# Norms folded into their neighbours in four stages of a hybrid decoder layer, and one block of hidden tiles kept on chip

## The edit

Five functions change, and the order of rows in one weight.

*Delta chunks.* The norm matmuls, the big square and the copy of the sums go. PE transposes the raw k of the next chunk behind slot 10 and the raw q behind the product with the state, ahead of slot 11; ACT squares each head's 128 columns out of the bank with an accumulator, four behind slot 10 and four behind slot 11:

```diff
-            def square(c):
-                act.wait_ge(raw_loaded, c * 16 + 16)
-                act.activation(squares[:, :, :], raw[:, 0:8, :], ACT.Square).then_inc(squared, 1)
+            def square(c, n, first=False):
+                if not first:
+                    act.wait_ge(roots_done, c)
+                act.wait_ge(kq_raw_turned, 2 * c + n + 1)
+                for h in range(4 * n, 4 * n + 4):
+                    m = act.activation(squares[:, h, :], col(bank(n), h % 4), ACT.Square, accum_out=ss[:, h:h + 1])
+                m.then_inc(squared, 1)
...
-            def norms(c):
-                pe.wait_ge(squared, c + 1)
-                for i in range(8):
-                    m = pe.matmul(bank(3)[:, 2 * i:2 * i + 2], squares[:, (4 + i) % 8, :], ones[:, 0:2], start=True, stop=True)
+            def turn_raw(c, n):
+                pe.wait_ge(raw_loaded, c * 16 + 16)
+                for h in range(HEADS):
+                    m = pe.transpose(col(bank(n), h), raw[:, 4 - 4 * n + h, :], ident)
+                m.then_inc(kq_raw_turned, 1)
...
                 slot(c, par, 10)
                 if more:
-                    pe.wait_ge(ss_kept, c + 2)
+                    turn_raw(c + 1, 0)
...
+                if more:
+                    turn_raw(c + 1, 1)
                 slot(c, par, 11)
```

```diff
+            def evacuate(b, par, j):
+                act.wait_ge(prod_done, b * KD + (j + 1))
+                act.activation(out[:, par, j, :], prod_ps[:, j % 7, 0:TB], ACT.Copy)
+                if j >= 3:
+                    act.wait_ge(sums_done, b * (KD - 1) + (j - 2))
+                act.activation(sq[:, j % 2, :] if j else acc[:, :], prod_ps[:, j % 7, 0:TB], ACT.Square).then_inc(bank_read, 1)
...
+            def block_work(b, par, first=False, last=False):
+                if not first:
+                    root(b - 1)
+                if not last:
+                    split_mix(b + 1, 1 - par)
...
-                    if not first and j == 2:
-                        mean(2 * b - 2)
-                    if not first and j == 7:
-                        mean(2 * b - 1)
+                    if not first and j == 1:
+                        mean(b - 1)
...
+            def block_work(b, par, first):
+                for j in range(1, KD):
+                    if not first and j == 1:
+                        invert(b - 1)
+                    add_square(b, j)
+                    if not first and j in (1, 2):
+                        scale(b - 1, 1 - par, j - 1)
+                    if not first and j in (3, 4):
+                        add_x(b - 1, 1 - par, j - 3)
...
+            for b in range(NB):
+                if b < NB - 2:
+                    load_mix(b + 2)
+                for half in range(2):
+                    sp.wait_ge(x1_done, 2 * b + half + 1)
+                    sp.dma_start(t["x1"][b][:, HALVES[half], :], x[:, HALVES[half], :]).then_inc(stored, 16)
+                if b < NB - 1:
+                    load_x(b + 1)
```

*Gate and up.* The stage reads x1 in half blocks through a ring and is written as the input stage is, with the gain in the split and the mean matmuls behind the first two column tiles of each block. DVE multiplies both banks by rstd; silu works on chip, and a third DVE operation multiplies:

```diff
+            def normed(row, b, bank, count):
+                dve.wait_ge(prod_done, count)
+                dve.tensor_tensor(row[:, block_cols(b)], ps[:, bank, 0:TB], rstd[:, block_cols(b)], ALU.mult).then_inc(evacuated, 1)
+            def gated(b, into, up_count, gate_count):
+                dve.wait_ge(evacuated, up_count)
+                dve.wait_ge(gates_done, gate_count)
+                dve.tensor_tensor(into, act_row[:, block_cols(b)], gate[:, block_cols(b)], ALU.mult).then_inc(acts_done, 1)
...
+            def hidden_tile(j, keep):
+                for b in range(NB):
+                    dve.wait_ge(acts_done, j * NB + (b + 1 - NB))
+                    normed(gate, b, b, j * (2 * NB) + (b + 1))
+                dve.wait_ge(stored, j * 16)
+                for b in range(NB):
+                    normed(act_row, b, b, j * (2 * NB) + (NB + b + 1))
+                    into = kept[:, bass.ds(j - 1, 1), :].rearrange("p o t -> p (o t)") if keep and b == 0 else act_row[:, block_cols(b)]
+                    gated(b, into, j * (2 * NB) + (NB + b + 1), j * NB + (b + 1))
...
+            split_hi(2, 0, 2 * NB - 1)
+            root(NB - 1)
+            silu(NB - 2, 2 * (NB - 2) + 1)
+            split_hi(3, 1, 2 * NB)
```

```diff
-A_PARTS = (0, 2, 6, 12, KF)
+KEPT = 16
+A_PARTS = (0, 4, 10, KEPT, KF)
...
             load_w(0, 0, 0)
-            load_a_part(0, 0)
             load_w(0, 1, 0)
-            for n in range(1, len(a_loaded)):
-                load_a_part(0, n)
+            load_a_part(0, len(a_loaded) - 1)
...
-        "w_down": tiles_of(i["w_down"][0], KF, KD),
+        "w_down": tiles_of(np.roll(i["w_down"][0], -P, axis=0), KF, KD),
```

*Last stage.* The norm is folded in as in the output projection; POOL adds in halves, but DVE adds the last half of the last block, and the store is in halves:

```diff
                     act.activation(gated[:, par, j, :], gate_ps[:, j % 2, 0:TB], ACT.Sigmoid).then_inc(sigmoids_done, 1)
-                act.wait_ge(gated_done, b * KD + KD)
-                act.activation(sq[:, :, :], gated[:, par], ACT.Square).then_inc(squares_done, 1)
-                act.wait_ge(means_done, b + 1)
-                act.activation(ssum[:, :], mean_ps[:, 0:TB], ACT.Sqrt, bias=eps[:, 0:1]).then_inc(roots_done, 1)
+                    if j:
+                        square(b, par, j - 1)
+                    elif not first:
+                        root(b - 1)
+                square(b, par, KD - 1)
...
+                    if j >= 2:
+                        add_square(b, j - 1)
+                    if j == 0 and not first:
+                        invert(b - 1)
+                    if j == 1 and not first:
+                        scale(b - 1, 1 - par)
+                add_square(b, KD - 1)
```

More of the change, by code:

```diff
@@ L1044, in chunk @@
                     m.then_inc(z_done, 1)
-                    if more and level == 3:
-                        pe.wait_ge(m_done, c + 1)
-                        norms(c + 1)
                     slot(c, par, level + 3)
@@ L2128, in wait_at_least @@
+            blocks(dve, block_work)
+            invert(NB - 1)
+            for half in range(2):
+                scale(NB - 1, 0, half)
+                add_x(NB - 1, 0, half)
+KEPT = 16
 def wait_at_least(engine, semaphore, value):
@@ L2158, in gate_and_up, with block_cols @@
         block = ctx.enter_context(nc.Block())
+        xh = [kept[:, r * HALF:(r + 1) * HALF, :] for r in range(RING)]
+        def block_cols(b):
+            return slice(b * TB, (b + 1) * TB)
         @block.sync
@@ new lines, in _ @@
+            split_hi(0, 0, None)
+            act.wait_ge(gain_loaded, 16)
+            prepare(0)
+            split_hi(1, 1, None)
+            for u in range(1, NU):
+                prepare(u)
+                square(u - 1)
+                if u >= 3 and u % 2:
+                    root(u // 2 - 1)
+                if u >= 5 and u % 2:
+                    silu(u // 2 - 2, 2 * (u // 2 - 2) + 1)
+            square(NU - 1)
+            split_hi(2, 0, 2 * NB - 1)
+            root(NB - 1)
+            silu(NB - 2, 2 * (NB - 2) + 1)
@@ L2233, in _, with mean @@
         def _(pe):
-            def project(c, par, read, count, waited):
+            pe.wait_ge(consts_set, 2)
+            def mean(b):
+                if b:
+                    pe.wait_ge(roots_done, b)
+                for u in (2 * b, 2 * b + 1):
+                    pe.wait_ge(adds_done, u + 1)
+                    for q in range(2):
+                        m = pe.matmul(ps[:, MEAN_BANK, 0:TB], ones_mean[:, :], xh[u % RING][:, q, :],
+                                      start=u == 2 * b and q == 0, stop=u > 2 * b and q == 1)
+                    m.then_inc(halves_summed, 1)
@@ new lines, in products @@
+            def products(b, bank, par, first=False):
+                for k in range(KD):
+                    if first and k % HALF == 0:
+                        pe.wait_ge(h_lo_done, 2 * b + k // HALF + 1)
+                    w = slice(k * P, (k + 1) * P)
+                    mm = hi_lo_products(pe, ps[:, bank, 0:TB], w_hi[:, par, w], w_lo[:, par, w],
+                                        h_hi[:, k, block_cols(b)], h_lo[:, k, block_cols(b)], k == 0, k == KD - 1)
+                mm.then_inc(prod_done, 1)
```

460 lines of the change are left out of this document (263 added, 197 removed).

## The computation

```python
def rmsnorm(x, g):
    return x * lax.rsqrt(jnp.mean(x * x, axis=-1, keepdims=True) + 1e-6) * g

h = rmsnorm(x, g_pre_mix); proj = h @ w_in
# q, k, v of the delta rule: short convolution, silu, then
q = l2norm(q) * (DN_DK ** -0.5); k = l2norm(k)
o_dn, state = gated_delta_chunked(q, k, v, beta, g)      # 16 chunks of 128 here
...
x = x + rmsnorm(mix @ w_out, g_post_mix)
gt, up = jnp.split(rmsnorm(x, g_pre_ffn) @ w_gate_up, 2, axis=-1)
x = x + rmsnorm((jax.nn.silu(gt) * up) @ w_down, g_post_ffn)
x = x + rmsnorm(jax.nn.sigmoid(x @ w_ple_gate) * (p @ w_ple_proj), g_ple)
```

## The kernel as it stood

| | us |
|---|---|
| median of 3 runs (lowest, highest) | 4159.49 (4156.65, 4162.06) |
| profiled execution, its own time | 4153.71 |
| its span, first to last instruction | 4151.9 |
| PE busy | 3564.3 (86%) |
| DVE busy | 1519.6 (37%) |
| ACT busy | 1152.6 (28%) |
| POOL busy | 820.3 (20%) |
| mean granted clock of TensorE | 0.923 |

### Profiler output for the unedited kernel

How to read it: one execution, slowest core, us unless ns; L and a number is a source line. 1 busy time by engine, 2 the same in 40 slices (tenths; PEclk the granted TensorE clock), 3 DMA queues, 4 the chain that set the end, 5 groups by cost and what they waited for, 6 DMA issues and landing times. The chain is left out here.

```text
span 4151.9 us, 61683 instructions
## 1 busy us (share of the span) xinstructions
PE 3564.3 (86%) x25194; PEld 3370.2 (81%) x25194; DVE 1519.6 (37%) x1923; ACT 1152.6 (28%) x2113; POOL 820.3 (20%) x428
## 2 busy tenths in 40 slices
PE   7998999678888888846684999999999799997886
PEld 6898999467777777736673999999999799997885
DVE  6542122245565656644286100000000134442443
ACT  4111122155455555510232111011011144332322
POOL 3010111111111111111320101111011155553122
PEclk9999999688999999965897999999999899998998
DMA  3223334333322333263433443311111255553210
GB/s 111 59 68 75 132 146 167 108 107 89 78 67 76 88 88 81 55 178 99 139 130 137 144 160 122 126 56 41 41 61 41 97 178 199 194 186 130 108 72 34
DMA packets 266412, 443.19 MB, mean 107 GB/s; under 512 B 56019, under 2 KB 209427, under 8 KB 250820
## 3 DMA queue, kind: packets, MB, share of 16 engines
q1 hardware_dynamic: 266252, 440.79, 33.3%
HBM read 300.13 MB, written 174.14 MB: 114 GB/s over the span
## 5 line engine op out<-in xcount | busy, mean ns | idle before, releaser
L78 PE MATMUL pd_prod<-pd_h_hi,pd_whi 128*128 128x412 f32 x1760 | 614.6, 349 | 33.8 <-DVE pd_h_lo L2259 33.8
L79 PE MATMUL pd_prod<-pd_h_hi,pd_wlo 128*128 128x412 f32 x1760 | 616.0, 350 | 0.0
L80 PE MATMUL pd_prod<-pd_h_lo,pd_whi 128*128 128x412 f32 x1760 | 615.9, 350 | 0.0
L78 PE MATMUL pa_proj<-pa_h_hi,pa_whi 128*128 128x412 f32 x1160 | 411.0, 354 | 55.2 <-DVE pa_h_lo L408 24.4
L79 PE MATMUL pa_proj<-pa_h_hi,pa_wlo 128*128 128x412 f32 x1160 | 410.0, 353 | 0.0
L80 PE MATMUL pa_proj<-pa_h_lo,pa_whi 128*128 128x412 f32 x1160 | 408.6, 352 | 0.0
L2268 DVE TENSOR_TENSOR pd_act<-pd_prod,pd_gate 128x412 f32<-128x412 f32 x110 | 64.6, 587 | 907.0 <-PE pd_prod L80 907.0
L78 PEld LDWEIGHTS pd_prod<-pd_h_hi,pd_whi 128*128 128x128 f32 x1760 | 331.1, 188 | 37.7 <-issue 29.6
L78 PE MATMUL pe_prod<-pe_ahi,pe_whi 128*128 128x412 f32 x880 | 312.4, 355 | 29.2 <-DVE pe_alo L2485 22.6
L79 PEld LDWEIGHTS pd_prod<-pd_h_hi,pd_wlo 128*128 128x128 f32 x1760 | 331.2, 188 | 2.2
L80 PEld LDWEIGHTS pd_prod<-pd_h_lo,pd_whi 128*128 128x128 f32 x1760 | 331.0, 188 | 1.4
(11 more groups left out here) (356 smaller groups left out, 6278.4 us busy)
## 6 DMA issues: line engine op xcount, KB each, us to landing
pe_w<-in_w_down SPq DMA_DIRECT2D x80, 704.0 KB, 4.0
scratch_at<-pa_work SPq DMA_DIRECT2D x24, 1024.0 KB, 4.4
pb_qkv<-scratch_at SPq DMA_DIRECT2D x32, 768.0 KB, 6.9
scratch_a<-pd_act SPq DMA_DIRECT2D x22, 1030.0 KB, 5.2
pd_w<-in_w_gate_up SPq DMA_DIRECT2D x44, 512.0 KB, 5.8
out_new_cache_k<-in_cache_k SPq DMA_DIRECT2D x8, 2046.0 KB, 11.1
out_new_cache_v<-in_cache_v SPq DMA_DIRECT2D x8, 2046.0 KB, 16.2
pa_w<-in_w_in SPq DMA_DIRECT2D x29, 512.0 KB, 5.7
```

The costliest lines, as they stand in the source:

```text
L78: pe.matmul(out, w_hi, a_hi, start=first, stop=False)
L79: pe.matmul(out, w_lo, a_hi, start=False, stop=False)
L80: return pe.matmul(out, w_hi, a_lo, start=False, stop=last)
```

## Timing with the edit

Change in run time: -3.5%.

The changed kernel takes 4011.1 us (median of 4 runs, 4009.2 to 4017.0), beside 4160.8 for the kernel before on the same chip: ratio 0.9645, 95% interval 0.9632 to 0.9658. The forecast was 4025, range 3992 to 4078, gain 134.5; the medians give a gain of 149.6, and the two profiled executions (spans 4151.9 and 4007.4) one of 144.5.

| stage | before | after | difference | forecast |
|---|---|---|---|---|
| input, bias, samples | 822.7 | 821.1 | -1.6 | 0 |
| delta chunks | 953.9 | 911.0 | -42.9 | -32 |
| merge of the parts | 200.6 | 204.6 | +4.0 | 0 |
| output projection | 291.2 | 239.4 | -51.8 | -50 |
| gate and up | 1017.3 | 1023.8 | +6.5 | +6 |

The account below looks back on a forecast made before the run. Only PE work counts in gate and up; waits and turns between engines count in delta chunks and output projection. -32 - 50 + 6 - 13.5 - 45 = -134.5; 4159.5 - 134.5 = 4025 us, range 3992 to 4078.

Parts of the forecast that it names:

- the slow spells: Delta chunks: PE at half speed for a moment right after the norm matmuls; 0.3 us a chunk, between 0 and 1.4.
- a cover: Delta chunks: the state update on DVE, for which the closing mean also waits, covers ACT's squares at the chunk's end.
- the prologue: Delta chunks: eight squares follow the transposes in the prologue, +1 us.
- rival B: All goes better: slow stretches in the chunks vanish (-20), first boundary and tail not held (-10): 3995 us; chance 0.12.
- the hold: Output projection, first boundary: DVE's adds queue behind POOL's 7.26 us mix split; block 1 starts 5 us worse than ordinary.
- The bound of -53: Delta chunks: the forecast's lower bound, if the slow stretches go entirely.
- Rival E: Gate and up: PE comes to wait for DVE at every group, +260 us, 4285 us; chance 0.03.
- runs 12.4 plus 2 for the slow clock at its start: Down projection, first column tile: starts about as early, takes 12.4 plus 2 us, ends near 3314; stage -13.5.
- Rival D: Down projection: weights or the remaining tiles bind the first column tile; 13.5 us given back, 4038 us; chance 0.07.
- the last gated tile: Last stage: DVE still makes it behind the split of the next x, 1.7 us in a block of 47.6.
- the 11 us that the estimate by the page held against gate and up: Gate and up: at 2.66 us a switch, four inner blocks each up to 2.8 us longer, gain 11 us smaller.
- the case that had 0.55: Whole kernel: the forecast itself with the small errors of its terms, 4003 to 4047 us; chance 0.55.

Follow-up runs that it names:

- the chunks undone: The changed kernel with its delta chunks alone put back as in the kernel before: 4052.9 us, ratio 0.9763.
- the pair of experiments: The changed kernel with unread products added on PE at level 3 of each delta chunk: eight of two columns, 4049.8 us; seven of 128 columns, 4033.8 us.
- The kernel with nothing kept: The changed kernel with the gate stage storing every block and the down projection loading all 22 tiles of the first: 4014.0 us, ratio 0.9663.
- the kernel with all five edits: The changed kernel with kept tiles split early, POOL's splits held, mix 1 before x, six banks emptied early, last add on DVE: 4016.0 us, ratio 0.9612.

## Review

### Why the prediction was right or wrong

**Delta chunks: right in kind, 11 us too small.** The working was 15 chunks at -2.2 us (-1.9 for the norm products, -0.3 for the slow spells, and squares of 3.1 on ACT under a cover) and +1 in the prologue. Measured are 15 periods at -2.56 (-38.4 for -33), the first closing mean 80.2 us after the stage's first transfer for 84.2 (-4.0 for +1), and -0.5 behind the last. So half of the miss lies in the periods and half ahead of them.

The terms of a period: the path of the products is 1.6 for 1.9. The squares take 2.0 us and not 3.1 (an exponential with an accumulator, the nearest row, comes every 0.38, a square of the same 128 columns every 0.25), which changes nothing in the sum, since they lie under the cover. The slow spells were priced at 0.3. Between the first and the last closing mean PE is at its lower level for 112.6 us in the kernel before and 102.4 after, which is worth at most 5.1 us, 0.3 a chunk; with the chunks undone it is 102.4 too, and then they are worth nothing. So the 1.1 to 1.7 us of the pair of experiments are not what this change won, and rival B's first half, that the slow stretches vanish (-20), didn't come. Of the 2.3 to 2.6 us by which a chunk got shorter (against the chunks undone and the kernel before), some 0.7 is in no term that was tried; its cause stays open. The bound of -53 counts 0.3 of the spells twice: 15 x 1.1 more would be -48.5. The prologue's gain is open too: the first closing mean comes 80.1 to 82.7 us after the first transfer in the nine traces with these chunks. The cover was as stated: the closing mean waits for the state and not for ACT, and 2.06 us of more squares lengthen its waits from 12.3 to 15.5 us in all, 0.2 a chunk.

**Output projection: right in each step, but for where the hold falls.** A block is 38.1, the tail 18.9 for 18.8, and POOL holds DVE's first add at the first boundary as described. The forecast put 5 us for the hold between the first block's last evacuation and the second's. It falls half ahead of that, on the first block's own evacuations: the last of them starts 67.0 us after the stage's first transfer for 64.5 before (+2.5), and the next block takes 39.5 for 38.1 (+1.4). Together 3.9; emptying the banks first gives 4.5. The Trainium skill (SBUF — State Buffer, "Who interferes with whom") has a DVE instruction with two SBUF inputs and a GpSimd one that reads SBUF contend for a port; the trace agrees, with 6.04 us for an add of 0.59 beside a split of 7.25. Another 2.9 us lay in the order of two loads, which the forecast didn't see.

**Gate and up: right.** The first matmul comes 11.0 us after the stage's first transfer for 14.1 (-3.1, forecast -1.6), and the third column tile 62.2 us behind it (2249.3 - 2187.1; forecast 61.0). A pair is 44.93. The two errors of size cancel. Rival E is out: PE is busy for 1005 of 1024 us.

**Down projection: the step that failed.** It was "It took from 3299.95 to 3327.64, 27.7 us for 66 matmuls", and "runs 12.4 plus 2 for the slow clock at its start", which was built on it. 3327.64 is ACT's first evacuation, and ACT had weights to split ahead of it. On PE the 66 matmuls had ended 19.7 us after the first one started: 12.4 of their own, 2.8 waiting for a low part and 4.5 by the clock, which was at its lower level for 9.0 us. So there were 5 us to win in this tile and not 13.3.

The changed kernel doesn't win them either. Its 66 matmuls take 22.8 us, for 14.4 forecast. With the tiles on chip at once, ACT hands them to DVE in a row, and DVE's eleven low parts run beside POOL's splits of the weights, 17.07 us for eight that take about 0.95 each alone. PE waits for them 4.5 us in three places, and its clock is at the lower level for 12.9 us of the tile (0.50 and 0.55 of full speed in the first two stretches of 5 us, and 0.66 in the fourth, behind a wait of 2.03). The same exclusion had been used for the output projection, and the rows of the down projection's adds were quoted for it; it wasn't asked again here, where a transfer no longer spaced DVE's work. The first matmul comes 3.9 us earlier (10.4 us after the first transfer for 14.3; forecast: about as early), so the tile ends 0.9 us earlier, 33.2 for 34.1.

The 6.6 us came three column tiles later. In the kernel before the fourth takes 18.5 us, after a wait for its weights' low part and at the lower clock level for a while; in the changed kernel it takes 12.3, without a wait. Timeline of PE in the kernel before:

```profile
3347.76 0.71 PE L78 MATMUL pe_prod<-pe_ahi,pe_whi 128*128 128x412 f32 x1 [3.35 <-POOL pe_wlo L2385]
```

ACT splits the second column tile's weights behind the first block's loaded tiles. That was 28.5 us after the stage's first transfer (3314.17) and is 16.3 now (3216.17), and the weights that the fourth tile waited for reach ACT at 50.1 us for 57.4. The forecast had this path only as a loss of a microsecond by transfers that move forward. The kernel with nothing kept bears the reading out: its first tile ends at 32.8 us, and its fourth takes 19.1.

With the kept tiles split early and POOL held back the stage takes 532.5 (534.1 in the kernel with all five edits), 14 to 15.5 us under the kernel before, so a gain of 13.5 was there to be had, by another way than the forecast's. Rival D (nothing gained) is out too: without the kept block the stage takes 551.3.

**Last stage: right in kind, 7 us too small.** The tail came as worked out, 21.5 for 21.3, with POOL's hold of the scalings in it. The block was charged 1.7 us for the last gated tile behind DVE's split of the next x. The views of waits of the four boundaries, before and after:

```profile
PE pf_mean L2704 <- DVE pf_ssum L2768: 21.3, 4, 5.3
PE pf_proj L78 <- DVE pf_gated L2765: 6.2, 4, 1.8
```

```profile
PE pf_mean L2868 <- DVE pf_acc L2925: 2.5, 1, 2.5
```

That wait for the gated tile (6.2 us in four blocks) had hung on the norms and went with them; what is left is one wait for the last mean, of the tail. A block is 45.6: 44.9 of products, 0.5 of mean (1.0 in the forecast) and little else. No run tries the gated tile's wait by itself.

**Table loads.** The root at 3812.45 starts 1.30 us after the load ahead of it, and the next load 0.62 after the root: no pause beside the loads. The Trainium skill (ScalarE: Activation LUTs, "What ACT_TABLE_LOAD costs") adds a drain and gives 2.66 us for a switch; the trace doesn't agree, and the 11 us that the estimate by the page held against gate and up did not come, that stage being at +6.5.

What came is the case that had 0.55. That the sum is only 10 us off is in part luck: the delta chunks and the last stage won 18 us more than forecast, the down projection 6.9 less, and the merge stage, which nobody edited, took 4.0 more. What the down projection won came at another place than the forecast had it.

### What to carry to other kernels

When a transfer that paced an engine's work is taken away, look at which engine's work it had been spacing, and price that work at its duration beside its neighbours, not alone: here DVE's subtractions of 0.95 us became 2.1 beside GpSimd's. And time a tile by the engine that makes it: an evacuation that stands in written order behind other work starts late for that reason alone (27.7 us for 19.7 here). A few very narrow matmuls in a busy stretch can be followed by a spell at the lower clock; before a gain is put down to that, compare the granted clock of the whole stretch in both kernels, and not one group.

### What the runs showed of the hardware that was not expected

Eight two-column fp32 matmuls (16 instructions, 1.95 us), put into the changed kernel, are followed by PE work at the lower clock level in 14 of 15 chunks; seven 128-column ones of nearly the same time (1.83 us) at the same place in none. Between 1.1 and 1.7 us a chunk hang on it in that kernel. In the kernel before, and with the chunks undone, the same two-column products are followed by a slow group in 9 and 8 of 15 chunks. The traces don't say why.
